# First stage of a fused decoder layer: order of ScalarE's roundings, input chunks loaded singly, conditioning row on another queue

**Profile.** One profiled execution on the slowest core, in us unless ns is written; L12 is line 12 of the kernel. 1 busy time (PEld: TensorE's weight loads), 2 busy tenths in 40 slices (PEclk: granted clock), 3 DMA queues, 4 the chain that ended last, 5 costly groups with the idle time before them and its releaser, 6 DMA issues.

```text
span 598.4 us, 7224 instructions; the slowest of 8 cores (592.9 to 598.4 us)
## 1 busy us (share of the span) xinstructions
PE 575.9 (96%) x2799; PEld 410.4 (69%) x2799; DVE 343.6 (57%) x551; ACT 203.3 (34%) x314; POOL 38.3 (6%) x49
## 2 busy tenths in 40 slices
PE   7799999999999999999999999999999999999995
PEld 5678788888888888888888878775466645443431
DVE  2678545754575566556565647798899483220002
ACT  3336453222223222221232236634527275241110
POOL 0000000000000000000000001105362100000000
PEclk9999999999999999999999999999899999999998
DMA  7999963857666766765778963236787997999993
GB/s 197 313 316 328 321 235 117 258 182 225 209 216 230 224 209 206 245 202 195 237 232 246 278 202 133 91 121 200 237 250 231 319 337 260 283 339 337 312 330 133
DMA packets 39781, 142.63 MB, mean 238 GB/s; under 512 B 4546, under 2 KB 4802, under 8 KB 39748
## 3 DMA queue, kind: packets, MB, share of 16 engines
q1 hardware_dynamic: 39748, 142.18, 74.6%
HBM read 141.90 MB, written 0.26 MB: 238 GB/s over the span
## 4 chain that ended last, share of the span: by engine, by line
PE 81%; DMA 8%; DVE 6%; ACT 3%; issue 2%; POOL 0%; DVEq 0%; SPq 0%; ACTq 0%; POOLq 0%
PE bank L573 18%; PE bank L575 18%; PE bank L574 18%; PE bank L596 12%; DMA raw<-stream 5%; DMA ada<-w_ada_t 2%; PE bank L633 1%; PE bank L641 1%; PE bank L640 1%; PE bank L756 1%; PE bank L855 1%; PE bank L686 1%; PE bank L834 1%; PE bank L687 1%; PE bank L690 1%
## 5 line engine op out<-in xcount | busy, mean ns | idle before, releaser
L1285 DVE TENSOR_TENSOR w_lo<-raw,w_hi 128x1024 fp32r<-128x1024 f32 x70 | 85.7, 1226 | 127.5 <-ACT w_hi L978 127.3
L978 ACT ACTIVATE w_hi<-raw 128x1024 fp32r<-128x1024 f32 (+1 forms) x76 | 79.4, 1046 | 195.5 <-PE bank L575 169.0
L573 PE MATMUL bank<-u_hi,w_hi 128*128 128x512 f32 x328 | 128.3, 391 | 0.7 <-ACT tmp L1040 0.7
L574 PE MATMUL bank<-u_lo,w_hi 128*128 128x512 f32 x328 | 127.7, 389 | 0.0
L575 PE MATMUL bank<-u_hi,w_lo 128*128 128x512 f32 x328 | 127.7, 389 | 0.0
L1308 DVE SCALAR_TENSOR_TENSOR ada<-ada,c_act 128x1024 f32<-128x1024 f32 x72 | 86.4, 1218 | 10.9 <-ACT c_act L1031 8.0
L573 PEld LDWEIGHTS bank<-u_hi,w_hi 128*128 128x128 f32 x328 | 61.6, 188 | 17.3 <-issue 3.6
L575 PEld LDWEIGHTS bank<-u_hi,w_lo 128*128 128x128 f32 x328 | 61.6, 188 | 13.0
L574 PEld LDWEIGHTS bank<-u_lo,w_hi 128*128 128x128 f32 x328 | 61.6, 188 | 12.6
L573 PE MATMUL bank<-h_hi,w_hi 128*128 128x512 f32 x176 | 69.1, 393 | 1.2 <-DVE h_lo L1370 1.1
L575 PE MATMUL bank<-h_hi,w_lo 128*128 128x512 f32 x176 | 68.6, 390 | 0.0
(11 more groups left out here) (291 smaller groups left out, 695.4 us busy)
## 6 DMA issues: line engine op xcount, KB each, us to landing
raw<-stream SPq DMA_DIRECT2D x118, 512.0 KB, 8.9
ada<-w_ada_t SPq DMA_DIRECT2D x72, 512.0 KB, 6.3
raw_ada<-stream SPq DMA_DIRECT2D x20, 512.0 KB, 12.0
raw_inputs<-stream SPq DMA_DIRECT2D x20, 512.0 KB, 18.1
raw_xa<-stream SPq DMA_DIRECT2D x16, 512.0 KB, 9.1
raw_tmp<-stream SPq DMA_DIRECT2D x8, 512.0 KB, 16.9
raw_pinned<-stream SPq DMA_DIRECT2D x4, 512.0 KB, 7.0
xa<-x_t SPq DMA_DIRECT2D x3, 512.0 KB, 12.9
```

Of the source, the lines that this page charges most:

```text
L573: mm(psum[:, :], hi[:, w], x_hi[:, k, :], start=k == 0, stop=False)
L574: mm(psum[:, :], hi[:, w], x_lo[:, k, :], start=False, stop=False)
L978: return nc.scalar.activation(to, of, ACT.Copy, scale=scale)
L1285: tt(lo[:, :], raw[SLOT[u]][:, :], hi[:, :].bitcast(F32), ALU.subtract).then_inc(lo_ready, 1)
```

**Timings so far.**

| | us |
|---|---|
| median of 3 runs | 602.64 (600.59 to 620.02) |
| the profiled execution | 600.46, span 598.4 on the slowest core |
| busy in the span | PE 575.9, DVE 343.6, ACT 203.3, POOL 38.3 |
| chain that ended last | PE 81%, DMA 8%, DVE 6%, ACT 3% |
| stretch 22 to 30 us | PE 5.98 of 8.00, DVE 4.99, ACT 2.42, DMA share 0.97 |
| stretch 46 to 54 us | PE 8.00 of 8.00, DVE 6.86, ACT 3.92, DMA share 0.94 |

**Computes.**

```python
# D_MODEL 1024, SEQ 512, D_FF 2816, float32, one layer
c_act = silu(c)
mod = c_act @ w_ada + b_ada
sh1, sc1, g1, sh2, sc2, g2, sh3, sc3, g3 = split(mod, 9)
f1 = swiglu(x * (1 + sc1) + sh1, ffn1_w_in, ffn1_w_out)
x = layer_norm(ALPHA * x + 0.5 * g1 * f1, ln1_g, ln1_b)
# ... two attention mixers, a second feed-forward layer
```

**Patch.** For each chunk ScalarE first waits for the input and for the scale and makes `u_hi` straight from the input; only then it waits for the weights and rounds them; last it makes the unrounded `tmp_u`, for which VectorE waits before it subtracts. Chunks 2 and 3 of the input are loaded one at a time instead of as a pair, with the semaphores to match. The row of c is issued from ScalarE's queue rather than SyncE's, and four small matmuls that add zero follow chunk 1 as well as chunk 0.

```diff
--- before.py
+++ after.py
@@ -57,6 +57,8 @@
 NSPLIT = 3
 
 ADA_RING = 4
+
+X_FIRST = (1, 2, 3, 4, 6)
 ADA_PACE = 1.25
 ADA_LAG = 3
 
@@ -306,10 +308,11 @@
 
 
         c_loaded, vec_loaded, con_loaded, rope_loaded = (sem(n) for n in ("c_loaded", "vec_loaded", "con_loaded", "rope_loaded"))
-        early = len(raw) - DC // 2
-        loaded = [sem(f"x_then_raw_loaded{k}") for k in range(DC // 2)]
+        early = len(raw) - len(X_FIRST)
+        loaded = [sem(f"x_then_raw_loaded{k}") for k in X_FIRST]
         half_loaded = sem("half_loaded")
-        x_loaded, raw_loaded = loaded, [sem(f"raw_loaded{i}") for i in range(early)] + loaded
+        x_loaded = {k: loaded[n] for n, k in enumerate(X_FIRST)}
+        raw_loaded = [sem(f"raw_loaded{i}") for i in range(early)] + loaded
         ada_loaded = [sem(f"ada_loaded{i}") for i in range(ADA_RING)]
 
         hi_ready, lo_ready, lo_ready_pool, units_done = (sem(n) for n in ("hi_ready", "lo_ready", "lo_ready_pool", "units_done"))
@@ -449,8 +452,6 @@
                     sp.wait_ge(ada_done, b - ADA_RING + 1)
                 sp.dma_start(ada[b_slot(b)][:, :], w_ada_t[ADA_ORDER[b]]).then_inc(ada_loaded[b_slot(b)], 16)
 
-            sp.dma_start(tmp[7][:1, :], c_row[:, :S]).then_inc(c_loaded, 16)
-            sp.dma_start(tmp[6][:1, :], c_row[:, S:]).then_inc(c_loaded, 16)
             load_ada(0)
             load_ada(1)
             sp.dma_start(xa[:, 0, :], x_t[0, :, 0, :]).then_inc(vec_loaded, 16)
@@ -458,10 +459,10 @@
             sp.dma_start(raw[SLOT[0]][:, :W], stream[0][:, :W]).then_inc(half_loaded, 16)
             sp.dma_start(raw[SLOT[0]][:, W:], stream[0][:, W:]).then_inc(raw_loaded[SLOT[0]], 16)
             for k in range(1, DC):
-                if k == 1:
-                    sp.dma_start(xa[:, 1, :], x_t[0, :, 1, :]).then_inc(x_loaded[0], 16)
+                if k < 4:
+                    sp.dma_start(xa[:, k, :], x_t[k // 2, :, k % 2, :]).then_inc(x_loaded[k], 16)
                 elif k % 2 == 0:
-                    sp.dma_start(xa[:, k:k + 2, :], x_t[k // 2]).then_inc(x_loaded[k // 2], 16)
+                    sp.dma_start(xa[:, k:k + 2, :], x_t[k // 2]).then_inc(x_loaded[k], 16)
                 load_ada(2 * k)
                 load_ada(2 * k + 1)
                 load_unit(k)
@@ -640,7 +641,7 @@
                     mm(bank[j][:, :], hi[:, cols[j]], u_lo[:, k, :], start=False, stop=False)
                     last = mm(bank[j][:, :], lo[:, cols[j]], u_hi[:, k, :], start=False, stop=k == DC - 1)
                 last.then_inc(units_done, 1)
-                if k == 0:
+                if k < 2:
                     for _ in range(4):
                         mm(bank[7][:, :P], v_cmp[:, :2, :].rearrange("p a d -> p (a d)"), ones_d[:, :], start=False, stop=False)
             for g, js in enumerate(GROUPS):
@@ -1007,16 +1008,16 @@
 
             def first_inputs():
                 for k in range(DC):
+                    act.wait_ge(*((x_loaded[k if k < 4 else k - k % 2], 16) if k else (vec_loaded, 32)))
+                    act.wait_ge(mod_ready, k + 1)
+                    scale, shift = aff[:, 0, k:k + 1], mod[:, k:k + 1]
+                    nc.scalar.activation(u_hi[:, k, :], xa[:, k, :], ACT.Identity, scale=scale, bias=shift).then_inc(uh_ready, 1)
                     if k:
                         hi_until(k)
-                    act.wait_ge(*((x_loaded[k // 2], 16) if k else (vec_loaded, 32)))
-                    act.wait_ge(mod_ready, k + 1)
                     if k >= 4:
 
                         act.wait_ge(u_ready, k - 3)
-                    nc.scalar.activation(tmp_u[k % 4][:, :], xa[:, k, :], ACT.Identity, scale=aff[:, 0, k:k + 1], bias=mod[:, k:k + 1]).then_inc(ub_ready, 1)
-                    act.wait_ge(ub_ready, k + 1)
-                    input_hi(k)
+                    nc.scalar.activation(tmp_u[k % 4][:, :], xa[:, k, :], ACT.Identity, scale=scale, bias=shift).then_inc(ub_ready, 1)
                     if k == 0:
                         first_hi()
 
@@ -1026,6 +1027,8 @@
                 act.wait_ge(*((added_done, k + 1) if k < DC - 1 else (stats_done, 1)))
                 copy(xa[:, k, :], xa[:, k, :], aff[:, 0, k:k + 1]).then_inc(ub_ready, 1)
 
+            for n in range(2):
+                act.dma_start(tmp[7 - n][:1, :], c_row[:, n * S:(n + 1) * S]).then_inc(c_loaded, 16)
             for n in range(2):
                 act.wait_ge(c_spread, n + 1)
                 nc.scalar.activation(c_act[:, n * S:(n + 1) * S], bank[n][:, :], ACT.Silu).then_inc(c_ready, 1)
@@ -1331,6 +1334,8 @@
 
             def input_lo(p, k):
                 dve.wait_ge(uh_ready, p * DC + k + 1)
+                if p == 0:
+                    dve.wait_ge(ub_ready, k + 1)
                 tt(u_lo[:, k, :], tmp_u[k % 4][:, :], u_hi[:, k, :].bitcast(F32), ALU.subtract).then_inc(u_ready, 1)
 
             def modulation(k):
```

**Effect.** New time over old: 1.0031, so close to no change.

The changed kernel took 602.81 us in the median (600.86 to 603.61, 12 runs) beside 601.4 us for the kernel before; the ratio is 1.0031, with a 95% interval of 1.0022 to 1.0041, so about 1.9 us slower. The interval given with such a difference comes from redrawing whole executions.

A forecast was written before the change was run, and what follows sets the result against it. The prediction took a VectorE and ScalarE loop of 6.6 us a chunk, above TensorE's 5.45 us, to bound the first stage. The first silu at some 66.8 us against 64.45, 2.3 us later, gave 604.3 us, range 600.8 to 607.5.

The forecast's parts named there:

- the first stage is off TensorE's pace: Up to the first silu at 64.45 us; TensorE is 96% busy behind it, so a shift should appear whole in the total.
- the early chunks gain 1 to 2 us: First stage: TensorE starts chunk 1 at 20.8 us instead of 22.08; early chunks gain 1 to 2 us, late ones lose more.
- the weights bind in the late chunks: ScalarE's row at 50.42 us waits for DMA; only 1.06 us of rounding left behind the landing would give 1.4 us back.
- The sum: First stage: chunk 1 at 20.8 us, six turns of 6.6 us, then 5.45 and 0.3 us; silu at some 66.8 us.
- a loop of 6.6 us: VectorE's 4.73 us, then hand-over 0.1, input about 0.75 and weights 1.1 us on ScalarE, exceeding TensorE's 5.45 us a chunk.
- six turns put the last chunk at 60.5 us: First stage: from TensorE's start of chunk 1 at 20.8 us, six turns of 6.6 us reach the last chunk at about 60.5.
- TensorE waits another 0.3 us for the low part: Last chunk: 0.3 us of waiting on top of 5.45 us of matmuls, which end at 66.3 us.
- the silu is 2.3 us later: End of the first stage: first silu at some 66.8 us against 64.45, so 2.3 us later.
- taking the row of c off SyncE's queue starts the large loads 0.7 us sooner: Start of the kernel: without the row of c on SyncE's queue the large loads start about 0.7 us earlier.
- The strongest way to the other side: First stage: VectorE's loop costs less, loads and TensorE set the pace near 5.4 us, early gains survive; about 600.8 us.

**Why the prediction was right, and which of its steps were not.**

The main cause, shown: the kernel became 0.3% slower because ScalarE now rounds the weights of a chunk behind the input, and so behind VectorE's scale of that chunk, while VectorE makes the next scale only behind its subtraction of those weights. The two engines form a loop of 6.39 us for each of the late chunks, in which TensorE has 5.4 us of work. The old kernel with this order of ScalarE and nothing else became 3.05 us slower (2.6 to 3.6), from 593.1 to 596.2 us, and the changed kernel with nothing but the weights put back ahead of the input was 0.9 us faster than the old one (1.6 to 0.2). These are mean spans of the cores whose granted clock was 0.99 or more.

Point by point:

- That the first stage is off TensorE's pace and a shift of it goes through to the end: held. The first silu moved by 1.6 us in the mean of the cores and the kernel by 1.9 us; from 100 to 200 us TensorE is busy 99.94% in both.
- That the early chunks gain 1 to 2 us and the late ones lose more: held. TensorE starts chunk 1 at 20.87 us (22.08 before); 20.8 was forecast. The scale of that chunk ends at 18.72 us (18.9 forecast, 19.60 before). In the mean of the eight cores chunk 2 starts 1.8 us earlier than before, chunk 5 at the same time and chunk 7 1.5 us later.
- That the weights bind in the late chunks before, as ScalarE's rounding at 50.42 us waits for a load: a misreading. TensorE had no idle time ahead of the chunks at 47.87, 53.31 and 58.75 us, so there an earlier landing or a shorter way behind it had nothing to give back; on that core it waited, behind chunk 0, only ahead of chunks 1 to 4, for 1.23, 1.94, 0.31 and 0.70 us. The sum did not use this gain in the late chunks.
- That VectorE and ScalarE form a loop of 6.6 us: the mechanism held, and the size was a little high; the parts counted, 4.73 and 1.95 us, add up to 6.68 and were rounded down. Measured are 6.39 us: VectorE's part is 4.49 us and not 4.73, as its subtraction for the input now starts 1.14 us behind that of the weights (53.90 and 55.04), while before it stood 1.36 us behind (46.22 and 47.58) and waited for `u_hi`. ScalarE's part is 1.90 us, where 1.95 was counted.
- That six turns put the last chunk at 60.5 us: measured 60.40, but on the slowest core that is luck, by two errors that cancel. Four turns took 6.39 to 6.40 us; two took 7.22 and 6.88 us, as the weights of chunk 3 landed late (ScalarE waited 0.72 us for them) and so did a block of w_ada (VectorE waited 0.40 us). On core 0, which had no such wait, all six took 38.37 us, 6.40 each, against the 39.6 us forecast. The forecast had left the loads out once the loop ruled.
- That TensorE waits another 0.3 us for the low part in the last chunk: missed, there was no such wait. `u_lo` is finished 1.71 us behind the start of the matmuls (62.11 and 60.40), and the eight high ones last until 62.47. The silu starts 5.79 us behind the last chunk (66.19 and 60.40), where 6.3 was counted, and so not at 66.8.
- That the silu is 2.3 us later, and the kernel at 604.3 us: the way was right, the size too high. The silu is 1.6 us later in the mean of the cores, by the turn and the wait above, and the kernel 1.9 us. The 604.3 us is 1.7 us above the 602.64 us known for the old kernel and not 2.3, a difference that the sum does not explain; measured are 602.81 us.
- That taking the row of c off SyncE's queue starts the large loads 0.7 us sooner: held for the issue (0.74 us against 1.42), missed for the row itself. It landed later, TensorE waited 1.39 us for it, and VectorE's first product moved from 8.04 to 9.47 us on the slowest core. Little of that reached the end, since before the first scale had also waited 1.22 us for the biases; it ends at 12.24 us against 11.99. The Trainium skill, DMA: Bandwidth & Descriptors, section "Issuing engines are not separate DMA queues", says that transfers issued by several engines run on the same 16 DMA engines and that only issue time is saved; the 0.68 us won at the issue agrees.
- The strongest way to the other side was that the loop would cost less and the early gains survive, at 600.8 us. That did not happen with the change as made; with the weights put back ahead of the input it did in part, 0.9 us faster than before (1.6 to 0.2), where 600.8 us meant 1.8.

How much the moved row of c costs by itself was not timed. With the row back in its old place the changed kernel was 2.65 us slower than the old one (2.2 to 3.1), but the changed kernel itself was not run beside it. It is small beside the loop: single input chunks, the row of c and the small matmuls, with ScalarE's old order, came out at 0.15 us faster (0.7 faster to 0.5 slower). The traces of one execution each point the same way. In the mean of eight cores the first scale starts at 10.76 us with the row in its old place, and at 11.32 and 11.28 us in the two kernels with the moved row; but the scale of chunk 1, with which the loop begins, starts at 17.71 against 18.00 and 17.89 us. An estimate from these rows is 0.2 to 0.3 us.

The cost of the loop is also not one number. Its turn is 6.39 to 6.40 us in both sets of runs, unless a load comes later still, while the old order takes what loads and TensorE allow (5.2 to 5.7 us a turn over the late chunks of the eight cores before); so where the loads land sooner, more should be lost. That fits the order alone costing 3.05 us in a set of runs in which the old kernel's cores took 593.1 us, and the whole change 1.9 us where they took 593 to 598 us, but these are two kernels, and it was not tested.

**What to carry to other kernels.**

Before an operation is moved ahead of another on one engine, follow what each waits for to the next turn: if A waits for another engine that in turn waits for B, putting A first closes a loop, and its turn is the sum of both engines' parts, however little each is busy (here VectorE is about 70% and ScalarE 40% busy in the turn). Compare that sum with the pace of the bottleneck, here 6.4 against 5.4 us. A gain at the first turns says little for a stage of eight; count the late ones. Rounding straight from the source instead of from the scaled copy could be had without the new order: with it, and the weights still rounded first, the kernel took 592.2 us, against 593.0 us without it and the same loads, a difference close to the noise (0.75 us, interval 0.1 to 1.5).

**What was not expected of the hardware.**

A row of 4 KB in two transfers, issued at 0.74 us on ScalarE's queue at the same time as two loads of 512 KB on SyncE's, reached TensorE at 5.06 us, on the slowest core; issued on SyncE's queue ahead of them it was there by 3.60 us. That is no accident of one core: in the three profiled kernels with the row on ScalarE's queue TensorE waited for it on all 24 cores, 0.3 to 1.4 us, and in the three with it on SyncE's queue on none. Being first in a queue of its own did not put it ahead. The Trainium skill, DMA: Bandwidth & Descriptors, section "Queues, rings and completion order", says that a DMA engine takes turns between its queues, a whole packet at a time; the delay fits that, but no run here shows the turns themselves.

Two ScalarE operations of which the second does not wait for the first also overlap slightly: `u_hi` takes 0.82 us, and `w_hi` starts 0.72 us behind its start (58.49 and 59.21). Before, the copy that waited for its own engine's result started 0.83 us behind it (51.39 and 52.22).
